# Fourteen matmuls on constant ones between the stages of a four-layer transformer kernel

## What was changed

Ahead of every stage but the first TensorE does 14 calls of `mm(bank[:, 0:P], ones[:], ones[:], start=True, stop=True)` into `pw[2]`. They stand in its program behind the last product of the stage before and ahead of the next stage's first wait; nobody reads what they write. `ones` is a constant 128x128 tile of f32.

```diff
             pe.wait_ge(ones_set, 1)
             sumsq(0)
             for i, (kind, blocks) in enumerate(STAGES):
+                if i:
+                    keep_busy(pw[2], 14)
                 if i == 1:
                     sumsq(i)
                 if kind == "ffn":
```

## The computation

```python
def swiglu(h, w1, w3, w2):
    return (jax.nn.silu(h @ w1) * (h @ w3)) @ w2

def first_block(...):
    cond = jax.nn.silu(c)
    for l in range(DEPTH):
        m = (cond @ w_mod[l] + b_mod[l]).reshape(bsz, 3, 3, D_MODEL)
        x = x + 0.5 * m[:, 0, 2][:, None] * swiglu(adaln_in(x, norm_g[l, 0], m, 0),
                                                   ffn_w1[l, 0], ffn_w3[l, 0], ffn_w2[l, 0])
        h = adaln_in(x, norm_g[l, 1], m, 1) @ w_in[l]
...
        x = x + m[:, 1, 2][:, None] * (mix @ w_out[l])
        x = x + 0.5 * m[:, 2, 2][:, None] * swiglu(adaln_in(x, norm_g[l, 2], m, 2),
                                                   ffn_w1[l, 1], ffn_w3[l, 1], ffn_w2[l, 1])
    return x
```

## The kernel as it stood

| | |
|---|---|
| time, median of 3 | 1686.09 us |
| profiled execution: its time, its span | 1684.23 us, 1682.4 us |
| TensorE matmuls busy | 1473.0 us (88%), 11160 matmuls |
| VectorE busy | 1383.8 us (82%) |
| ScalarE busy | 985.2 us (59%) |
| chain that ended last, by engine | PE 51%, DVE 33%, DMA 8%, ACT 5%, issue 3% |
| mean granted TensorE clock | 0.932 of full |

### Profiler output for the unedited kernel

How to read it: one execution, slowest core, us unless ns; L and a number is a source line. 1 busy time by engine, 2 the same in 40 slices (tenths; PEclk the granted TensorE clock), 3 DMA queues, 4 the chain that set the end, 5 groups by cost and what they waited for, 6 DMA issues and landing times.

```text
span 1682.4 us, 27728 instructions
## 1 busy us (share of the span) xinstructions
PE 1473.0 (88%) x11160; PEld 1404.2 (83%) x11160; DVE 1383.8 (82%) x2275; ACT 985.2 (59%) x1643; POOL 80.3 (5%) x152
## 2 busy tenths in 40 slices
PE   5896787778977988887899999899899999987997
PEld 4896776778977887766899999888899899867997
DVE  7597957789998998986788988796788888786986
ACT  4454545565566445653666766556666766676665
POOL 0012110001110110000000000000000000000000
PEclk8798988889998998999899999898899999999999
DMA  9499945559985996427697777434678677534773
GB/s 384 164 402 351 383 165 188 212 194 380 352 303 209 404 393 257 146 80 268 210 321 266 240 279 270 150 139 151 236 267 276 240 270 269 207 114 169 279 276 128
DMA packets 84972, 420.30 MB, mean 250 GB/s; under 512 B 9363, under 2 KB 9795, under 8 KB 58094
## 3 DMA queue, kind: packets, MB, share of 16 engines
q1 hardware_dynamic: 64478, 343.48, 56.0%
q0 software_dynamic: 20368, 75.06, 11.8%
HBM read 417.37 MB, written 1.13 MB: 249 GB/s over the span
## 4 chain that ended last, share of the span: by engine, by line
PE 51%; DVE 33%; DMA 8%; ACT 5%; issue 3%; POOL 1%; SPq 0%; DVEq 0%; POOLq 0%
PE pw L628 15%; PE pw L629 15%; DVE low_p L1963 10%; PE acc L628 8%; PE acc L629 8%; DVE modw L1796 5%; DVE low_d L1963 4%; DMA land_p<-stream 3%; DMA modw<-wmod 2%; DMA biasT<-wmod 2%; ACT hi_p L1448 1%; DVE proj L1943 1%; DVE gu L2093 1%; DVE a_lo L2098 1%; DVE x L2020 1%
## 5 line engine op out<-in xcount | busy, mean ns | idle before, releaser
L628 PE MATMUL pw<-h_hi,hi_p 128*128 128x256 f32 x2928 | 740.8, 291 | 54.6 <-DVE low_p L1963 37.4
L629 PE MATMUL pw<-h_lo,low_p 128*128 128x256 f32 x2928 | 731.1, 288 | 0.0
L628 PEld LDWEIGHTS pw<-h_hi,hi_p 128*128 128x128 f32 x2928 | 578.4, 198 | 71.1 <-issue 44.2
L629 PEld LDWEIGHTS pw<-h_lo,low_p 128*128 128x128 f32 x2928 | 578.3, 198 | 0.5 <-issue 0.2
L1963 DVE SCALAR_TENSOR_TENSOR low_p<-hi_p,land_p 128x1024 fp32r<-128x1024 f32 x418 | 507.5, 1221 | 71.4 <-ACT hi_p L1448 71.0
L1448 ACT ACTIVATE hi_p<-land_p 128x1024 fp32r<-128x1024 f32 x418 | 434.4, 1048 | 118.4 <-DMA land_p<-stream 118.2
L628 PE MATMUL acc<-a_hi,hi_d 128*128 128x256 f32 x1376 | 360.1, 296 | 59.0 <-DVE low_d L1963 58.6
L629 PE MATMUL acc<-a_lo,low_d 128*128 128x256 f32 x1376 | 355.8, 293 | 0.0
L628 PEld LDWEIGHTS acc<-a_hi,hi_d 128*128 128x128 f32 x1376 | 278.5, 202 | 66.5 <-issue 66.3
L629 PEld LDWEIGHTS acc<-a_lo,low_d 128*128 128x128 f32 x1376 | 279.1, 203 | 0.0
L1963 DVE SCALAR_TENSOR_TENSOR low_d<-hi_d,land_d 128x1024 fp32r<-128x1024 f32 x205 | 249.7, 1218 | 4.9 <-ACT hi_d L1448 4.8
(11 more groups left out here) (356 smaller groups left out, 1767.9 us busy)
## 6 DMA issues: line engine op xcount, KB each, us to landing
land_p<-stream SPq DMA_DIRECT2D x207, 1024.0 KB, 5.2
land_d<-stream SPq DMA_DIRECT2D x209, 512.0 KB, 5.7
modw<-wmod POOLq DMA_DIRECT2D x116, 512.0 KB, 8.2
biasT<-wmod POOLq DMA_DIRECT2D x12, 512.0 KB, 4.7
biasT<-bias_rows POOLq DMA_DIRECT2D x3, 1536.0 KB, 9.2
modw<-wmod SPq DMA_DIRECT2D x8, 512.0 KB, 11.2
biasT<-wmod SPq DMA_DIRECT2D x8, 512.0 KB, 14.6
biasT<-bias_rows POOLq DMA_DIRECT2D x1, 3072.0 KB, 13.2
```

The lines of the kernel that those rows point to most:

```text
L628: mm(o, lhs[0], rhs[0], start=start, stop=False, skip_group_check=True)
L629: return mm(o, lhs[1], rhs[1], start=False, stop=stop, skip_group_check=True)
```

## Measured

The kernel now needs 0.99% more time.

The changed kernel took 1699.68 us (median of 4 runs, 1696.02 to 1705.20); the kernel before, with one more run beside it, 1683.39 us (4 runs, 1679.19 to 1687.68). The ratio is 1.0099, 95% interval 1.0056 to 1.0143: 16.3 us slower by the medians, 16.7 by the ratio, between 9 and 24. The run that was profiled took 1705.20 us, the longest of the four.

A forecast was written before the change was run, and what follows sets the result against it. At the eleven stage passages the kernel was taken as bound by a chain through TensorE and VectorE. From 1686 us, plus 20 for seven passages, minus 3 for the clock, minus 1 absorbed: 1702 us, range 1693 to 1710.

The forecast's parts named there:

- The calls cost TensorE's own time where it had no wait: Into the seven stages not behind a mixer TensorE hardly waits, so calls are paid: 3.4 us into stage 9.
- The 3.4 us for 14 calls: Each added group: 14 calls are 28 matmuls at 0.12 us, about 3.4 us at full clock.
- Behind a mixer the calls vanish in the wait: Into stages 2, 5, 8 and 11 TensorE waits 5 to 7 us, so the calls there cost nothing.
- About 20 us for the seven entries: 3.4 us into stage 9, about 3.2 into stage 1, 2.3 to 3 each into 3, 4, 7, 10; seven passages together.
- about 1 us besides: Where VectorE is the limit, some delay is absorbed, about 1 us off the sum.
- 3 us back from a clock held at 2.4 GHz: Into stages 5, 8 and 11 filling 3.4 us of wait may hold 2.4 GHz, 1 us each.
- The other side: Clock raised at most entries, 2 us at each of eleven, delays dissolved by weight splitting: about 1681 us; no own chance.

## Afterwards

### Why the prediction was right, and which of its steps missed

**The calls cost TensorE's own time where it had no wait: right, and it is the main cause.** The forecast was 1702 us, in 1693 to 1710; the measured time is 1699.68 us, against 1683.39 us for the kernel before (ratio 1.0099). A kernel with the 14 calls ahead of stages 1, 3, 4, 6, 7, 9 and 10 alone took 1696.88 us, 11.5 us over before. With 28 calls there it took 1720.25 us. The second 14 calls thus cost 23.4 us over seven entries, 3.34 us each, and a group of 14 calls lasts 3.28 us in the trace. At these entries the first products stood ready to run: into stage 9 they follow the calls at once. The chain of work that ended last contains exactly these seven groups, at 3.12 us each, and none of the other four.

**The 3.4 us for 14 calls: right to within 0.4 us.** It was taken from 7 calls already in the kernel (14 matmuls in 1.83 us). Measured: 28 matmuls in 3.28 us, and 3.04 us from the start of the group to the product behind it. The first product behind a group came 2.6 to 3.1 us later than without it.

**Behind a mixer the calls vanish in the wait: right.** With the calls ahead of stages 2, 5, 8 and 11 alone the kernel took 1684.85 us, a ratio of 0.9992 (0.9974 to 1.0009). TensorE had waited 5.2 to 7.5 us there for activations from VectorE.

**About 20 us for the seven entries: too high.** The seven alone measured 11.5 us, at most 16. The term that was mis-sized is what the waits soon behind an entry take up: the forecast allowed 0.4 to 1.1 us at each of stages 3, 4, 7 and 10, nothing at stages 6 and 9, 0.2 at stage 1, and about 1 us besides. Matched matmul by matmul, from the last product of one stage to the 128th product of the next, the seven stretches grew by 12.9 us together in the changed kernel, although the groups had put about 21 us in. Some 2.0 us were taken up in stage 3, where a wait of 0.92 us ahead of the sum of squares disappears, 2.4 us in stage 7, where waits of 0.30 and 1.14 us disappear, 1.2 us in stage 6 and 1.1 us in stage 10. Stage 7 grew by 0.7 us with 14 calls and by 3.8 us with 28: what slack there was the first group used, and the second found none. Stage 4 was counted among those with short waits behind them and took up nothing: it grew by 3.1 us. Another 0.3 us or so at each entry is the length of a group, taken as 3.4 us.

**3 us back from a clock held at 2.4 GHz: the mechanism came, the gain did not.** Here the forecast had 1 us at each of stages 5, 8 and 11. With 14 calls the clock was granted at 1.00 into stage 8, where it had been 0.50, and the first product took 0.36 us instead of 0.55; into stage 11, behind 2.88 us of remaining wait, it still took 0.55. But from that first product to the second block of weights it was 1198.55 - 1190.30 = 8.25 us before the change and 1208.36 - 1200.10 = 8.26 us after. With 20 calls behind the mixers alone, which left 0.78 us of waiting ahead of stage 11 and none noted ahead of stage 8, the kernel took 1686.11 us beside 1685.48 (0.9988 to 1.0023). These products are paced by ScalarE and VectorE, which make `h_hi` and `h_lo` pair by pair; a faster TensorE waits 0.2 us for each pair and then longer for the next weights, here 2.86 us instead of 1.75. The forecast named that pacing and still gave it 1 us at each of three entries. Nor did the clock stay up: in stage 8 of the changed kernel it was at 0.50 again for the second block of weights, behind that longer wait. The first two blocks together took 14.8 us there, against 13.9 before. Over the six traces this stretch lies between 12.4 and 14.9 us with added calls at this stage and between 12.4 and 13.9 without, so neither a gain nor a loss is shown. The Trainium skill (TensorE: Matmul & The Clock Gate, Part 1) says that activity of the engine is what lifts it to full clock; by that, filler in a wait can hold 2.4 GHz. These traces agree that it can for the first products of stage 8, while the time shows that here it buys nothing.

**Why the sum held all the same.** Two terms missed in opposite directions: the cost of the seven entries was 20 us forecast and 11.5 measured by themselves, the clock's return 3 us forecast and none shown. Added up, the parts measured alone (11.5 us at the seven, 0.6 us less behind the mixers) would leave the full change at about 11 us, where 16 were forecast. It measured 16.3 to 16.7, with an interval of 9 to 24 that holds either, so how near 1702 came owes something to chance. In the traces the seven stretches account for 12.9 us of the 16.7 by which the changed kernel's span grew behind the first call; the rest lies elsewhere, and no run places it.

**The other side**, that a raised clock at most entries and weights split ahead would bring 1681 us, did not come: the changed kernel was 16 us slower, and with 28 calls at the seven entries instead of 14 the time rose by about the full length of the further calls.

### What to carry to other kernels

Filler matmuls that hold the clock are free only inside a wait that is already there and longer than they are, so if they are used at all they belong there, not at every boundary: here four of eleven places were free and the other seven cost 1.6 us each for the first 14 calls and 3.3 us each for the next 14. Before spending anything on the clock, ask who paces the products behind the wait; where VectorE or ScalarE hands them over pair by pair, twice the TensorE clock only lengthens TensorE's waits. In two of the three traces with a raised clock into stage 8 it also fell again 7 us later, with the next block of weights. When the cost of an insertion is near the noise, insert it twice: the second dose found no slack here and showed the plain price. When two traces hold the same instructions in the same order, match them one by one, and start the stretch right ahead of the change: from 100 matmuls ahead of stage 4 the same 14 calls seem to cost 3.5 us in one trace and 0.9 in another, but that difference arose ahead of the calls, and from the last product ahead of them it is 3.1 us in both.

### What the runs showed of the hardware that was not expected

A halved TensorE clock can cost nothing even on products at the very start of a stage: the stretch from the first product of stage 8 to its second block of weights was 8.25 to 8.27 us in all six traces, three with the first products at 1.2 GHz and three at 2.4 GHz. The same stretch of stage 11 was 8.26 or 8.27 us in all six.

What wait the calls left ahead of a stage mattered, but not alone. Behind 0.78, 1.18, 1.20, 2.08 and 2.31 us left by the calls, the first product of a stage took 0.35 to 0.36 us, behind 2.21 us 0.44 us and behind 2.88 us 0.55 us. But with 14 calls behind the mixers alone, the first product of stage 5 still took 0.36 us behind 3.33 us, and the clock fell 1.9 us after it. In the kernel before, two equal waits, late in stages 6 and 8, ended at different levels:

```profile
1056.83 0.55 PE L628 MATMUL acc<-a_hi,hi_d 128*128 128x256 f32 x1 [3.43 <-DVE low_d L1963]
...
1324.03 0.36 PE L628 MATMUL acc<-a_hi,hi_d 128*128 128x256 f32 x1 [3.43 <-DVE low_d L1963]
```

So the length of a wait does not by itself foretell the level behind it.
